# A hybrid encoder layer on eight cores: TensorE's order within an attention slot

## The edit

In a slot TensorE runs scores, value products, transposes, where it ran scores, transposes, value products. The wait on `ev_d` (the copy `AS` of step n-3, which frees `pt` too) moves from the transposes to the value products, which now come first.

```diff
                     i.then_inc(qk_d, 1)
-                m = n - 2
-                if 0 <= m < NST:
-                    t = STEPS[m]
-                    e.wait_ge(su_d, m + 1)
-                    if m:
-                        e.wait_ge(ev_d, m)
-                    for hd in range(2):
-                        for b in range(t["c0"] // 128, 4):
-                            i = e.transpose(PT3[:, hd, b * 128:b * 128 + 128], AA[m % 3][:, hd, b * 128:b * 128 + 128], IDN[:])
-                    i.then_inc(tr_d, 1)
                 m = n - 3
                 if 0 <= m < NST:
                     t = STEPS[m]
                     hp, q, c, b0 = t["hp"], t["q"], t["c"], t["c0"] // 128
-                    if m + 1 >= NST:
-                        e.wait_ge(ev_d, m + 1)
+                    e.wait_ge(ev_d, m + 1)
                     if t["first"] and t["grp"]:
                         e.wait_ge(ot_d, t["grp"])
...
                     i.then_inc(av_d, 1)
+                m = n - 2
+                if 0 <= m < NST:
+                    t = STEPS[m]
+                    e.wait_ge(su_d, m + 1)
+                    for hd in range(2):
+                        for b in range(t["c0"] // 128, 4):
+                            i = e.transpose(PT3[:, hd, b * 128:b * 128 + 128], AA[m % 3][:, hd, b * 128:b * 128 + 128], IDN[:])
+                    i.then_inc(tr_d, 1)
```

## The program it belongs to

```python
def stick_breaking_attention(q, k, v):            # (B, H, S, 64), S = 2048
    for blk in range(S // 128):
        t0, t1 = blk * 128, (blk + 1) * 128
        z = einsum('bhqd,bhkd->bhqk', q[:, :, t0:t1], k[:, :, :t1]) * scale
        mask = arange(t1)[None, :] < arange(t0, t1)[:, None]
        log_1mb = where(mask, log_sigmoid(-z), 0.0)
        tail = cumsum(log_1mb, axis=3, reverse=True) - log_1mb
        attn = where(mask, exp(log_sigmoid(z) + tail), 0.0)
        outs.append(einsum('bhqk,bhkd->bhqd', attn, v[:, :, :t1]))
...
    merged = gates[..., :D] * y_pool + gates[..., D:] * y_sb
    x = x + rmsnorm(merged @ w_out) * g_post_mix
    h2 = rmsnorm(x, g_pre_mlp)
    x = x + rmsnorm(square(relu(h2 @ w_up)) @ w_down) * g_post_mlp
```

## Where the time went without the edit

| what | value |
|---|---|
| time, median of 3 runs (lowest to highest) | 1195.67 us (1194.49 to 1196.3) |
| span of the profiled execution, slowest core (all cores) | 1193.0 us (1180.1 to 1193.0) |
| PE busy | 1036.2 us, 87% |
| DVE / ACT / POOL busy | 683.2 (57%) / 585.6 (49%) / 404.0 us (34%) |
| mean granted TensorE clock of that core | 0.953 |
| PE scores L406, matmuls | x320, 58.2 us busy |
| PE transposes L417, matmuls | x1088, 91.1 us busy |
| first and last transposes, start | 61.7 and 986.3 us |
| chain of waits that ended last, share of the span | PE 59%, DVE 14%, DMA 11%, issue 8%, ACT 5%, POOL 1% |

### Its profile

One profiled execution on the slowest core, in us unless ns is written; L12 is line 12 of the kernel. 1 busy time (PEld: TensorE's weight loads), 2 busy tenths in 40 slices (PEclk: granted clock), 3 DMA queues, 4 the chain that ended last, 5 costly groups with the idle time before them and its releaser, 6 DMA issues.

```text
span 1193.0 us, 20318 instructions; the slowest of 8 cores (1180.1 to 1193.0 us)
## 1 busy us (share of the span) xinstructions
PE 1036.2 (87%) x6352; PEld 478.6 (40%) x6352; DVE 683.2 (57%) x897; ACT 585.6 (49%) x1064; POOL 404.0 (34%) x431
## 2 busy tenths in 40 slices
PE   3687887989799888789999997996999988969996
PEld 1243333444344433344444443443444443434442
DVE  2276586849864465378696547655666573253301
ACT  3365545654554545346656554446665642263211
POOL 0034453133344465333333445550233453200003
PEclk9888999999999998899999999997999999979998
DMA  8913696877574848933755364461232413923431
GB/s 176 244 38 80 150 176 110 280 148 171 117 147 99 169 105 215 247 111 109 205 138 181 93 156 126 162 242 73 106 107 71 142 54 115 291 106 129 154 142 71
DMA packets 29864, 171.65 MB, mean 144 GB/s; under 512 B 4288, under 2 KB 4288, under 8 KB 16192
## 3 DMA queue, kind: packets, MB, share of 16 engines
q1 hardware_dynamic: 23184, 129.32, 32.3%
q0 software_dynamic: 6576, 41.03, 20.9%
HBM read 173.62 MB, written 37.75 MB: 177 GB/s over the span
## 4 chain that ended last, share of the span: by engine, by line
PE 59%; DVE 14%; DMA 11%; issue 8%; ACT 5%; POOL 1%; DVEq 1%; POOLq 0%; ACTq 0%; SPq 0%
PE pd L481 16%; PE pd L486 14%; PE pd L463 7%; DVE RR L722 5%; PE pt L417 4%; PE pd L452 3%; PE pd L471 3%; DMA WS<-w_down 3%; PE pd L476 3%; PE po L431 3%; PE pz L406 3%; DMA WS<-w_gb 3%; DMA WS<-w_in 2%; PE pd L455 2%; DMA ATB<-x 2%
## 5 line engine op out<-in xcount | busy, mean ns | idle before, releaser
L722 DVE TENSOR_TENSOR_SCAN RR<-pz,RR,MSK 128x512 f32<-128x512 f32 x192 | 235.6, 1269 | 107.8 <-ACT pz L538 103.6
L826 POOL TENSOR_TENSOR AA<-RR 128x1024 bf16<-128x1024 f32 (+3 forms) x160 | 265.9, 1662 | 8.6 <-DVE RR L722 2.4
L481 PE MATMUL pd<-H,WS 128*128 128x512 bf16 x1024 | 237.2, 388 | 9.9 <-ACT H L567 5.2
L486 PE MATMUL pd<-WS,ATB 128*128 128x512 bf16 x1024 | 235.8, 384 | 5.5 <-DMA WS<-w_down 5.5
L538 ACT ACTIVATE pz<-pz 128x512 f32<-128x512 f32 (+3 forms) x320 | 151.4, 514 | 130.8 <-PE pz L406 130.5
L481 PEld LDWEIGHTS pd<-H,WS 128*128 128x128 bf16 x1024 | 97.8, 99 | 131.4 <-issue 23.3
L545 ACT ACTIVATE AS<-pt 128x1024 bf16<-128x1024 bf16 (+3 forms) x160 | 143.9, 900 | 6.6 <-PE pt L417 6.5
L781 DVE TENSOR_TENSOR ATB<-pd,HB 128x512 bf16<-128x512 f32 x128 | 87.3, 688 | 103.0 <-ACT HB L603 98.1
L603 ACT ACTIVATE HB<-pd 128x512 f32<-128x512 f32 x128 | 76.4, 597 | 141.4 <-PE pd L481 127.3
L486 PEld LDWEIGHTS pd<-WS,ATB 128*128 128x128 bf16 x1024 | 96.0, 98 | 121.0 <-issue 11.6
L463 PE MATMUL pd<-HT,WS 128*128 128x512 bf16 x512 | 124.4, 397 | 17.8 <-DMA WS<-w_gb 13.1
(11 more groups left out here) (92 smaller groups left out, 954.4 us busy)
## 6 DMA issues: line engine op xcount, KB each, us to landing
WS<-wbf SPq DMA_DIRECT2D x54, 1024.0 KB, 6.0
wbf<-WS SPq DMA_DIRECT2D x22, 1024.0 KB, 8.7
WS<-wbf SPq DMA_DIRECT2D x20, 768.0 KB, 5.6
WS<-w_up POOLq DMA_DIRECT2D x12, 1024.0 KB, 10.4
WS<-w_down POOLq DMA_DIRECT2D x12, 1024.0 KB, 11.1
WS<-w_gb POOLq DMA_DIRECT2D x12, 768.0 KB, 10.5
X<-x SPq DMA_DIRECT2D x16, 512.0 KB, 9.4
out<-X SPq DMA_DIRECT2D x16, 512.0 KB, 8.4
```

What stands on the lines that cost most here:

```text
L481: i = e.matmul(bank(u), wblk(u, 8 * (a % 4) + k), H2[:, k, :], start=k == 0, stop=k == 7)
L486: i = e.matmul(bank(u), AT[:, 8 * (j % 4) + f, a * 128:(a + 1) * 128], wblk(u, 4 * f, 512), start=j % 4 == 0 and f == 0, stop=j % 4 == 3 a ...
L722: e.tensor_tensor_scan(out=r[:, hd, c0 + 1:513], data0=PZ[(2 * n + hd) % 3][:, c0:512], data1=MSK[:, 0:512 - c0], initial=1.0 if t["diag"] ...
L826: e.tensor_tensor(out=AA[n % 3][:, :, c0:512], in0=r[:, :, c0:512], in1=r[:, :, c0 + 1:513], op=ALU.subtract).then_inc(su_d, 1)
```

## A guess before measuring

TensorE was taken as the bound, busy 87% of the span. Saving 17.6 us, less 4.5 us for `po` waits, left 13 us; two thirds, 9 us, off 1195.67 us gave 1186.7 us, range 1178 to 1195.

## Timing with the edit

The edit saved 0.64% of the run time.

| | before | after |
|---|---|---|
| time, median of 5 runs each | 1195.67 us | 1187.49 us |
| ratio, 95% interval | | 0.9936 (0.9921 to 0.9951) |
| the same, measured a second time | 1195.37 us | 1189.72 us, 0.9951 (0.9936 to 0.9966) |
| span of the profiled execution, slowest core | 1193.0 us | 1186.0 us |
| mean granted TensorE clock of that core | 0.953 | 0.955 |

A forecast was written before the change was run, and what follows sets the result against it.

The forecast's parts named there:

- A change of shape costs 0.11 us: TensorE's attention slot: three shape changes instead of four shrink it from 1.22 to about 1.11 us, 17.6 us over 160 slots.
- The first value products of a group wait for ScalarE's copy out of `po`: Transposes now behind that wait lose up to 0.44 us in each of 15 groups: 3.1 to 6.6 us, say 4.5.
- Two thirds of what is left counts: Of the remaining 13 us of TensorE time, 9 us shortens the run; waits for VectorE's scan and weight transfers take the rest.
- Later transposes delay nobody much: Transposes finishing 0.35 us later in a slot should delay nobody much, since ScalarE is still at the sigmoids.
- The strongest way to the other side: VectorE and transfer waits absorb all saved time, `po` waits stay on the path: 1202.3 us; chance of any slower result 0.07.

## Looking back

### Why the time fell, and why the prediction held

The main cause is that TensorE changes its tile shape (64*128, 128*64 or 128*128 in the timeline) three times per attention slot instead of four, because the transposes (128*128) now stand next to the dense unit of the same shape. A full slot (scores, value products and transposes between two dense units) went from 1.22 to 1.13 us, and TensorE's busy time fell by 14.8 us. Two tests separate this from the order as such. With the old order kept and the transposes made in the shape of the value products (128*64), a slot took 1.11 us and the kernel 1187.93 us, 8.0 us below the 1195.91 us before. With the scores put last, value products ahead of transposes was slower by 12.1 us than the other way round (1212.85 against 1200.76 us): there the transposes lose their dense neighbour, and 16 dense matmuls take 3.56 us before value products where they take 3.46 us before transposes. The Trainium skill, "TensorEngine Tiling (Array Packing)", section "Key Properties", says that changing the tiling mode drains the TensorE; the traces agree, at about 0.1 us for a change.

The forecast was 1186.7 us in a range of 1178 to 1195; 1187.49 us was measured, and 1189.72 us when it was measured a second time. Point by point:

- *A change of shape costs 0.11 us, so 160 slots save 17.6 us of TensorE time.* The mechanism was right, the size too large: 0.09 us over the 156 steps that a dense unit follows is 14.0 us, and TensorE's busy time fell by 14.8 us. The estimate took 0.44 us for transposes next to their own shape, from one dense unit, where they had stood behind a wait of 1.91 us; in the slots they took 0.46 us.
- *The first value products of a group wait for ScalarE's copy out of `po`, and the transposes behind them give back 3.1 to 6.6 us, say 4.5.* The waits were there, and their growth lies near the upper end: 6.1 us, from 4.0 us in 7 slots to 10.1 us in 11. As time on the end they cost less: with the old order put back in the 15 slots that begin a group, the waits fell by 5.9 us and the time by about 2 us (1187.51 against 1189.72 us on one chip).
- *Two thirds of what is left counts, the rest turns into waits for VectorE's scan and for weights.* That part of the saving is lost in such waits was seen, but the share is not a constant of the kernel. In the change itself 14.8 us less 6.1 us of `po` wait leave 8.7 us, and the time fell by 8.2 us once and by 5.7 us the second time, nine tenths and two thirds; the scan's wait hardly moved (36.5 to 37.2 us in the slowest core). With transposes in the value products' shape and no further `po` wait, some 15 us less of busy time gave 8.0 us, about half; the waits for the scan, for the weights `w_down` and for VectorE's work on `ATB` took 7.7 us more per core.
- *Later transposes delay nobody much.* ScalarE's wait for them before its copy grew from 6.5 us in 13 times to 14.8 us in 29, so they did delay it; TensorE met only 1.3 us of that directly, in one wait for that copy.
- *The strongest way to the other side, all of the saving absorbed (1202.3 us), did not come about.*

So the mechanism was right, and the number came out close partly by luck. The forecast had 17.6 - 4.5 = 13.1 us of TensorE time left after the `po` wait, where 14.8 - 6.1 = 8.7 us were measured, and the two thirds, taken from the chain of waits, then made up for this excess. Two thirds of the measured 8.7 us would have given 1189.9 us. How the remaining loss divides between VectorE, the weight transfers and the difference from core to core was not tried and stays open.

### What to carry to other kernels

Where matmuls of several tile shapes alternate, count the changes of shape around the whole round, with the neighbours outside it, and order or reshape the pieces so that equal shapes touch; read the price from the start-to-start times in the timeline, here about 0.1 us each. Then look at what the piece that now comes first waits for: the work that used to fill this wait is stuck behind it, and an exception for the few rounds in which it happens can win a part back, here about 2 us. Where other engines and transfers are as close behind as here, much of such a saving is lost: about half came out (8.2 of 14.8 us, and 8.0 of some 15 us with the reshaped transposes).

### What the runs showed of the hardware

Transposing a 128x128 block in two halves of 64 columns cost no more TensorE time than in one piece. Sixteen half transposes (128*64) took 0.47 us to the next group of their own shape, eight whole ones (128*128) 0.46 us to theirs. Each half moves as much as a whole one (128x128 in the timeline), so sixteen at the whole ones' pace, one after another, would take an estimated 0.9 us: the halves must run two at a time, side by side. So a tile shape can be chosen for its neighbours.

The weight loads show the change of shape too. The timeline of the weight loads after, one slot:

```profile
637.96 0.10 PEld L406 LDWEIGHTS pz<-KT,QT 64*128 64x128 bf16 x2 [0.42 <-issue]
638.28 0.25 PEld L420 LDWEIGHTS po<-AS,VV 128*64 128x64 bf16 x8 [0.23 <-issue]
638.62 0.45 PEld L431 LDWEIGHTS pt<-IDN,AA 128*128 128x128 bf16 x8
639.03 4.90 PEld L478 LDWEIGHTS pd<-H,WS 128*128 128x128 bf16 x24
```

At each change of shape the first load starts within 0.01 us of its own matmul (637.96, 638.28, 638.62 against 637.96, 638.28, 638.63); from transposes to the dense unit, without a change, it starts 0.06 us ahead (639.03 against 639.09), under the matmuls still running. Over the whole trace, slots with a wait aside, these leads have medians of 0.00 and 0.05 to 0.06 us.
